# One step of a hybrid decoder layer: query projections moved ahead of the samples' linear-attention step, top-k masks built set by set

## The diff under test

The dq projections that came after tile 8 are issued inside its turn, ahead of the samples' products with the stored state; ACT keeps them there. A mask's sign step, count and five mask steps are done for one set at a time, in the order 6, 5, 4, 3, 0, 2, 1. The first four come before DVE's update of the samples' state, the last three are spread, a step at a time, over the attention units. PE's wait for the samples' state is met once DVE has read the PSUM banks (`STATE_READ`); POOL's wait for it is met after the decay, as before.

```diff
         s_state_samp = sem("s_state_samp")
+        STATE_READ, STATE_DECAYED = 1, 2
+        n_tiles_sought = NT - 2
+        MASK_ORDER, MASKS_FIRST = (6, 5, 4, 3, 0, 2, 1), 4
+        LATE_MASKS = ((0, 4), (2, 14), (1, 24))
...
-            pool.wait_ge(s_state_samp, 1)
+            pool.wait_ge(s_state_samp, STATE_DECAYED)
             for j in range(2):
                 pool.dma_start(a_out["gla_state_sample"][0, :, 2 * j:2 * j + 2].rearrange("b a k v -> (a k) b v"), state_in[:, :, j, :]).then_inc(s_states_out, 16)
...
                     project(job_of["gr_part", 0, 0])
+                if c == NT:
+                    for n in range(first_dq, n_jobs):
+                        project(n)
 
                 pe.wait_ge(s_attn_masked, c + 1)
...
                     mm.then_inc(s_kv, 1)
-            for n in range(first_dq, n_jobs):
-                project(n)
...
-            pe.wait_ge(s_state_samp, 1)
+            pe.wait_ge(s_state_samp, STATE_READ)
             pe.wait_ge(s_o_kept, TILES)
...
-            pe.wait_ge(s_masks, NT - 1)
+            pe.wait_ge(s_masks, MASK_ORDER.index(n_tiles_sought) + 1)
...
                 if c == NT:
+                    rstd_gla(c - 1)
+                    act.wait_ge(s_pool_steps, OWN_ROWS)
+                    for n in range(first_dq, n_jobs):
+                        keep(n)
                     act.wait_ge(s_inter, 1)
...
-                if c >= 1:
+                if 1 <= c < NT:
                     rstd_gla(c - 1)
...
-            act.wait_ge(s_pool_steps, OWN_ROWS)
-            for n in range(first_dq, n_jobs):
-                keep(n)
...
-                for j, (i, r, width) in enumerate(rowsets):
-                    own.did(dve.tensor_scalar(score[i][0:r, 0:width], score[i][0:r, 0:width], top_sign[0:r, j:j + 1], None, ALU.mult))
-                own.wait()
-                count_above([top_cut[0:r, j:j + 1] for j, (i, r, width) in enumerate(rowsets)], ALU.is_gt)
-                own.wait()
-
-                own.did(dve.tensor_scalar(top_want[:, :], top_count[:, :], -1.0, float(TOPK), ALU.mult, ALU.add))
+            MASK_STEPS = 8
+
+            def mask_step(j, step):
...
+                own.wait()
+                if step == 0:
+                    own.did(dve.tensor_scalar(x, x, top_sign[0:r, j:j + 1], None, ALU.mult))
+                elif step == 1:
...
+                    own.did(dve.tensor_scalar(mark, x, cut, None, ALU.is_gt, ALU.add, accum_out=top_count[0:r, j:j + 1]))
+                elif step == 2:
+                    own.did(dve.tensor_scalar(top_want[0:r, j:j + 1], top_count[0:r, j:j + 1], -1.0, float(TOPK), ALU.mult, ALU.add))
+                elif step == 3:
+                    own.did(dve.tensor_scalar(mark, x, cut, None, ALU.is_equal))
+                elif step == 4:
+                    own.did(dve.tensor_tensor_scan(run, mark, mark, 0.0, ALU.add, ALU.max))
...
-                    for j in range(MASKS_FIRST):
+                    make_mask(MASK_ORDER[0])
+                    mix_gla(c - 1)
+                    for j in MASK_ORDER[1:MASKS_FIRST]:
                         make_mask(j)
...
                 else:
-                    mix_gla(c - 1)
                     dve.wait_ge(s_o, TILES)
                     for q, bank in enumerate((2, 3, 4, 7)):
                         s2 = state_in[:, 2 * q:2 * q + 2, :, :].rearrange("p b j v -> p (b j v)")
                         n = own.did(dve.tensor_tensor(s2, s2, psum[:, bank, :], ALU.add))
                     own.wait(n)
+                    dve.sem_inc(s_state_samp, 1)
                     for j in range(2):
                         s2 = dve.tensor_tensor(state_in[:, :, j, :], state_in[:, :, j, :], e_seq[:, j, :].unsqueeze(2).to_broadcast([P, NSEQ, DV]), ALU.mult)
                     s2.then_inc(s_state_samp, 1)
             mix_gla(TILES - 1)
-            for j in range(MASKS_FIRST, n_sets):
-                make_mask(j)
...
+            late_mask_step = {first + step: (j, step) for j, first in LATE_MASKS for step in range(MASK_STEPS)}
...
                 normalise(u)
+                if u in late_mask_step:
+                    mask_step(*late_mask_step[u])
```

More of the change, by code:

```diff
@@ L2231, in find_cuts @@
                 own.did(dve.tensor_tensor(top_cut[:, :], top_cut[:, :], top_sign[:, :], ALU.mult))
-                for j, (i, r, width) in enumerate(rowsets):
-                    own.did(dve.tensor_scalar(score[i][0:r, 0:width], score[i][0:r, 0:width], top_sign[0:r, j:j + 1], None, ALU.mult))
-                own.wait()
-                count_above([top_cut[0:r, j:j + 1] for j, (i, r, width) in enumerate(rowsets)], ALU.is_gt)
-                own.wait()
-                own.did(dve.tensor_scalar(top_want[:, :], top_count[:, :], -1.0, float(TOPK), ALU.mult, ALU.add))
-            def make_mask(j):
+            MASK_STEPS = 8
+            def mask_step(j, step):
                 i, r, width = rowsets[j]
@@ L2244, in make_mask @@
                 mark, run = marks[0:r, 0, 0:width].bitcast(F16), marks[0:r, 1, 0:width].bitcast(F16)
-                if j >= 1:
-                    dve.wait_ge(s_masks, j)
-                own.did(dve.tensor_scalar(mark, x, cut, None, ALU.is_equal))
                 own.wait()
[L2249 to L2258, removed]
+                if step == 0:
+                    own.did(dve.tensor_scalar(x, x, top_sign[0:r, j:j + 1], None, ALU.mult))
+                elif step == 1:
+                    if MASK_ORDER.index(j) >= 1:
+                        dve.wait_ge(s_masks, MASK_ORDER.index(j))
+                    own.did(dve.tensor_scalar(mark, x, cut, None, ALU.is_gt, ALU.add, accum_out=top_count[0:r, j:j + 1]))
[5 more added lines that the diff above has]
+                    own.did(dve.tensor_tensor_scan(run, mark, mark, 0.0, ALU.add, ALU.max))
+                elif step == 5:
+                    own.did(dve.scalar_tensor_tensor(mark, run, top_want[0:r, j:j + 1], mark, ALU.is_le, ALU.mult))
+                elif step == 6:
+                    own.did(dve.scalar_tensor_tensor(mark, x, cut, mark, ALU.is_gt, ALU.add))
+                else:
+                    dve.tensor_scalar(x, mark, -BIG, BIG, ALU.mult, ALU.add).then_inc(s_masks, 1)
+            def make_mask(j):
+                for step in range(MASK_STEPS):
+                    mask_step(j, step)
             BITS_OF_CHUNK = (1, 2, 1, 2, 2, 3, 2, 3)
@@ L2337, in mask_and_min @@
                 if i >= 2:
-                    dve.wait_ge(s_masks, i - 1)
+                    dve.wait_ge(s_masks, MASK_ORDER.index(i - 2) + 1)
                 banks = psum[:, score_bank(u):score_bank(u) + (width + 511) // 512, :].rearrange("p c s -> p (c s)")[:, 0:width]
```

## The program it belongs to

```python
def layer_forward(x, c, gla_state0, dsa_fn, gla_chunk_len, w_ada, ...):
    h = modulate(rms_norm(x, norm1_g), sh_a, sc_a)
    gq, gk, gv, glog, gr, dq, dk, dv, iq, ik, iw = project_heads(h, w_in, w_gla_gate2, b_gla_gate)
    gla_state, go = gla_scan(gla_state0, gq, gk, gv, glog, gla_chunk_len)
    mix = jnp.concatenate([gla_output(go, gr, gla_norm_g, x.dtype), dsa_fn(dq, dk, dv, iq, ik, iw)], axis=-1)
    x = x + g_a * (mix @ w_out)
    h2 = modulate(rms_norm(x, norm2_g), sh_m, sc_m)
    x = x + g_m * hmoe(h2, w_rg, b_rg, w_re, b_re, w_eg, w_eu, w_ed)

def one_block(xs):                       # dsa_prompt, 128 queries; dsa_sample is the same over cached pages
    sc = indexer_scores(iq_b, iw_b, ik)
    sc = jnp.where(kpos[None, None, :] <= pos_b[None, :, None], sc, -jnp.inf)
    _, idx = lax.top_k(sc, topk)
    valid = idx <= pos_b[None, :, None]
    return sparse_attend(q_b, _gather_rows(dk, idx), _gather_rows(dv, idx), valid)
```

## Where the time went without the edit

| what | value |
| --- | --- |
| time, median of 3 (range) | 1155.92 us (1151.87 to 1157.27) |
| the profiled execution: its own time, its span | 1157.74 us, 1156.1 us |
| PE busy | 1050.3 us, 91% of the span |
| DVE, ACT, POOL busy | 602.1, 413.6, 125.0 us |
| granted PE clock, 412.4 to 423.2 us | 0.61 |
| granted PE clock, 423.2 to 441.9 us | 0.50 |
| granted PE clock, 441.9 to 449.0 us | 0.99 |
| DVE: state additions L2303 / state decay L2306 | 2.48 / 2.36 us |
| DVE: first mask instruction to last, L2247 to L2256 | 436.62 to 479.40 us |

### One profiled run, no edit

The page is one execution under the profiler, slowest core; times in us unless marked ns, Lnnn a source line. Parts: engine busy times, 40 slices in busy tenths (PEclk is TensorE's granted clock), DMA queues, the critical chain, the costliest instruction groups (busy, mean ns, idle before and its releaser), DMA issues. The chain is left out here.

```text
span 1156.1 us, 14976 instructions
## 1 busy us (share of the span) xinstructions
PE 1050.3 (91%) x4888; PEld 482.6 (42%) x4888; DVE 602.1 (52%) x1294; ACT 413.6 (36%) x920; POOL 125.0 (11%) x197
## 2 busy tenths in 40 slices
PE   4799999999999959979999999964999999999955
PEld 2464433344455435544444444432433333333322
DVE  2500689999899999646665133344122222222246
ACT  5421653640595532467776211120111111111113
POOL 0302000000000002530000000002011111111042
PEclk9899999999999968989999999985899999999987
DMA  9603516530500032445001021126988683776548
GB/s 342 229 12 91 219 37 255 189 109 0 110 1 1 1 92 78 138 135 129 1 1 37 19 88 58 60 89 236 372 336 332 246 294 126 271 259 249 186 169 318
DMA packets 72565, 170.81 MB, mean 148 GB/s; under 512 B 26567, under 2 KB 43063, under 8 KB 62121
## 3 DMA queue, kind: packets, MB, share of 16 engines
q1 hardware_dynamic: 57996, 122.77, 30.3%
q0 software_dynamic: 14496, 47.12, 11.3%
HBM read 237.18 MB, written 23.91 MB: 226 GB/s over the span
## 5 line engine op out<-in xcount | busy, mean ns | idle before, releaser
L1466 PE MATMUL psum<-mem 128*64 128x512 f32 x768 | 174.1, 607 | 2.4 <-DMA mem<-in_w_exp_up 1.3
L993 PE MATMUL psum<-mem 128*128 128x512 f32 (+1 forms) x384 | 150.9, 550 | 3.4 <-DMA mem<-in_w_in 2.8
L1011 PE MATMUL psum<-mem 128*128 128x512 f32 x320 | 141.1, 596 | 0.0
L1378 PE MATMUL psum<-mem 128*128 128x512 f32 x256 | 111.1, 592 | 0.7 <-issue 0.7
L993 PEld LDWEIGHTS psum<-mem 128*128 128x128 f32 x384 | 73.4, 195 | 71.8 <-issue 59.5
L1466 PEld LDWEIGHTS psum<-mem 128*64 128x64 f32 x768 | 54.2, 139 | 104.7 <-issue 100.5
L1011 PEld LDWEIGHTS psum<-mem 128*128 128x128 f32 x320 | 59.9, 190 | 78.8 <-issue 77.5
L1490 PE MATMUL psum<-mem 128*64 128x512 f32 x384 | 87.6, 598 | 2.4 <-DVE mem L2506 2.4
L2514 DVE TENSOR_TENSOR mem<-psum,mem 128x256 f32<-128x256 f32 x24 | 10.2, 424 | 149.7 <-ACT mem L1944 149.7
L2099 DVE TENSOR_SCALAR_CACHE_REDUCE marks<-mem,top_try_low 128x384 uint16<-128x384 uint16 (+2 forms) x96 | 84.5, 942 | 0.6
L2099 DVE TENSOR_SCALAR_CACHE_REDUCE marks<-mem,top_try 128x384 bf16<-128x384 bf16 (+2 forms) x90 | 79.2, 942 | 0.5
(11 more groups left out here) (396 smaller groups left out, 1368.7 us busy)
## 6 DMA issues: line engine op xcount, KB each, us to landing
mem<-in_w_exp_gate SPq DMA_DIRECT2D x48, 1024.0 KB
mem<-in_w_exp_up SPq DMA_DIRECT2D x48, 1024.0 KB
mem<-in_w_exp_down SPq DMA_DIRECT2D x48, 1024.0 KB
mem<-in_w_ada SPq DMA_DIRECT2D x24, 1024.0 KB, 14.9
y_of_slot<-mem POOLq DMA_DIRECT2D x24, 512.0 KB, 4.0
mem<-in_x_prompt SPq DMA_DIRECT2D x16, 512.0 KB, 4.9
mem<-in_w_in SPq DMA_DIRECT2D x3, 2048.0 KB, 7.9
h_rows<-mem POOLq DMA_DIRECT2D x8, 512.0 KB, 2.9
```

The source lines that it names most:

```text
L993: mm = pe.matmul(bank[0:rows(i), 0:width], h_t[:, k, cols(i)], w[:, k, 0:width], start=(k == 0), stop=(k == KT - 1))
L1011: mm = pe.matmul(bank[:, 0:n_t], w[:, k, c0:c0 + P], h_t[:, k, t0:t0 + n_t], start=(k == 0), stop=(k == KT - 1))
L1378: mm = pe.matmul(psum[0:r, 2 * (i % 2) + c, :], mix_t[:, k, cols(i)], w_out[:, k, c * 512:(c + 1) * 512], start=(k == 0), stop=(k == KT - 1))
L1466: mm = pe.matmul(psum[half_rows(half), 2 + u, :].rearrange("p (n f) -> p n f", n=2), x_slot_t[:, u, k, half_rows(half)], gate_up_w[2 * u + ...
```

## Measured

New time over old: 1.0110, so slower.

The changed kernel takes 1167.32 us (median of four, 1165.72 to 1168.36) where the kernel before takes 1155.47 us beside it: 1.1% slower, ratio 1.0110 with a 95% interval of 1.0074 to 1.0146. The profiled executions span 1166.7 and 1156.1 us.

The account below looks back on a forecast made before the run. PE was taken to set the time. A 9.6 us later score_set(0), about 1.5 us for narrow masks' steps and 1.5 us for the clock were summed to 12.5 us more: 1168.4 us, range 1160.5 to 1175.5.

Parts of the forecast that it names:

- The pause isn't filled: Ahead of tile 8's state products: PE's 10.87 us idle time stays, as the second moved projection's bank frees near 424.9.
- The samples' products end near 465 and the decay near 470: PE's products with the stored state end near 465 instead of 438; additions and decay add 2.5 + 2.4 us.
- GpSimd's chain carries the delay: POOL behind the decay: stores, page loads and samples' queries take 16.7 us, so they end at 486.6.
- Which wait binds: At the samples' first scores: PE waits for POOL's samples' queries, ready at 486.6, so score_set(0) starts 9.6 us later.
- The late mask steps: Narrow masks' steps, up to 1.5 us each, fall partly into early attention units where PE waits for DVE: about 1.5 us.
- The clock: PE's new wait may cost it the full clock again: 1.5 us.
- The three terms: Later score_set(0) 9.6 us, narrow masks' steps about 1.5 us, clock lost at PE's new wait 1.5 us; sum given as 12.5.

## Review

### Why the prediction was right

The forecast was 1168.4 us; the measured median is 1167.32. The main cause of the loss: the change makes the samples' state later (its decay ends at 470.5 us of the profile instead of 454.1), and GpSimd waits for that state before it issues loads of key pages that don't need it, so TensorE stands 7.16 us for the pages. With those loads and the layout of the samples' queries issued ahead of that wait (the far pages with a wait of their own for the samples' products), and the rest as in the changed kernel, the time fell to 1161.04 us (ratio to before 1.0062, instead of 1.0110). With the three narrow masks also made in VectorE's pause, instead of between the attention units, it was 1158.38 us (1.0020).

- **The pause isn't filled.** The forecast said that the second moved projection needs the bank that ScalarE frees only at 424.9, when it has kept tile 8's gate projection. The second projection started at 425.82, behind an idle time of 10.88 us that ends at that very copy. With the gate projection put behind the query projections (and GpSimd's loads ahead of its wait, three masks ahead of the state) the pause vanished, and the kernel took 1145.11 us; with GpSimd's order put back it was gone as well. Shown.
- **The samples' products end near 465 and the decay near 470.** Measured 465.4 and 470.5, with VectorE's four wide masks done at 460.7 (forecast 461). The low clock behind the pause cost the second projection 1.6 us (8.81 instead of 7.2), where 3 had been allowed, and the start was 0.9 us late, by as much as the whole profile was late ahead of the changed lines.
- **GpSimd's chain carries the delay.** Right in kind, mis-sized in one term: 16.7 us were forecast from the decay to the end of the samples' queries (the four rows that it names add up to 16.5, and the profile before has 16.9 from end to end); 12.7 were measured. The queries' eight copies took 1.36 us instead of 5.11, because VectorE no longer made masks beside them. With the projections moved but the masks made as before, VectorE did, and the copies took 5.11 us again.
- **Which wait binds.** The forecast named the samples' queries, for which the samples' first scores (score_set(0)) wait: 9.6 us late. The queries were ready at 483.15, and TensorE reached the scores at 484.06: it was held at the key pages just ahead, for which the forecast had no wait, and the scores came 7.07 us late. So the step that failed is which of GpSimd's results ends the wait, and with it 2.5 us. It follows from the copies: with 5.11 us for them, in the kernel with only the projections moved, the queries did end the wait, at 486.26, close to the forecast 486.6.
- **The late mask steps.** Forecast 1.5 us; TensorE's waits for VectorE in the prompt's attention grew by 2.4 us (4.9 to 7.3), and fell to 4.2 with the three narrow masks made in one go in VectorE's pause. Mis-sized by about one microsecond, the other way than the term before.
- **The clock.** 1.5 us had been allowed for new waits. Between the late pages and score_set(0) the granted clock was 0.54 from 480.6 to 484.1 (16 transposes in 3.52 us; 16 such take 2.0 at full clock). That is 1.5 us, but inside the 7.07 us and not on top of them.

The three terms summed up to 12.5 us (12.6 as they stand). At the start of the out projection the profiles are 7.07 + 2.1 = 9.2 us apart, of which 0.9 stood ahead of the changed lines, so the change itself accounts for about 8.3. The 11.85 us between the medians are no better explained than that: in the two profiles 1.4 us more lie behind the last changed line, and the rest is the difference between these single executions and the medians, within the interval of the ratio (which reaches from 8.6 to 16.9 us). The mechanism and the way the time moves were right; that the median came within 1.1 us is partly luck.

A gain was within reach: with the gate projection ahead of the last dq projection, one dq projection behind the products, two wide masks ahead of the state and GpSimd's loads ahead of the state's store, the kernel took 1139.67 us, ratio to before 0.9865 (0.9827 to 0.9903).

### What to carry to other kernels

Before a step is moved later, follow what waits for it on every engine's program, the idle ones above all: an engine that issues in order holds up all loads behind one wait, though none of them needs what is waited for. Before work is moved into a pause, look for the buffers that it needs and who frees them; with two banks in turn, a job that is kept late blocks the next but one. A work item put in the last place of a queue of jobs is late for every consumer: with tile 8's gate projection made last, behind three query projections that follow the products, VectorE, which scales tile 8's output with it, stood idle for 21.23 us, and the kernel took 1161.04 us.

### What the runs showed of the hardware

GpSimd's eight small copies (64 x 32) took 1.36 us while VectorE was idle, 5.11 us while it made masks in the kernel before, and 1.75 to 3.85 us in other kernels of this study. Which of VectorE's instructions held them can be read copy by copy. A copy beside an idle VectorE took 0.20 to 0.22 us. In the kernel before, one took 2.11 us and ended within 0.01 us of a TENSOR_TENSOR_SCAN of 2.33 us, and one took 1.29 us and ended 0.07 us behind a SCALAR_TENSOR_TENSOR of 1.28 us. In all profiles, each of the 27 copies that took more than 0.225 us ended within 0.08 us of the end of one of these two or of a TENSOR_SCALAR, while the 16 copies that lay wholly beside a TENSOR_SCALAR_CACHE_REDUCE took 0.20 to 0.22 us. This agrees in kind with the Trainium skill, "SBUF — State Buffer", section "Who interferes with whom", by which GpSimd and VectorE share a pair of ports as an exclusive lock. The sixteen page loads that GpSimd issued differed little (8.82 us beside an idle VectorE, 9.02 beside masks).

TensorE's granted clock fell to the level of 1.2 GHz in the midst of nearly unbroken work: with GpSimd's loads issued ahead of its wait, and nothing else repaired, it was 0.57 from 485 to 497 us with TensorE busy all 12 us, and 0.50 from 486.7 to 495; before that, from 474.5 to 485, TensorE had been busy for 10.04 of 10.5 us at 1.00. In the fastest kernel (1139.67 us) it stayed at 1.00 through the same instructions, and so it did in the changed kernel, from 484.1 to 505.8 us, though TensorE had stood idle for 7.16 us shortly before. What decides between them stays open; it is worth about 3 us in this stage.
